# Squares summed by TensorE in rounds, the inverse root read from PSUM, conv1 two tiles behind conv0, and dt in fp32 column groups

### What is the reference?

```python
mod = (c @ ada_w[l] + ada_b[l])[:, None, :]
shift_mix, scale_mix, gate_mix, shift_mlp, scale_mlp, gate_mlp = jnp.split(mod, 6, axis=-1)
h = rms_norm(x, norm_mix_g[l]) * (1.0 + scale_mix) + shift_mix
(da_q, da_k, da_v, sw_q, sw_k, sw_v, ssm_z, ssm_xbc, ssm_dt, gate_logits) = _split(h @ w_in[l], IN_SPLITS)
...
# in mamba2_ssd: a causal convolution of 4 taps over xbc, silu, and
dt = jax.nn.softplus(dt_raw.astype(jnp.float32) + dt_bias.astype(jnp.float32))
A = -jnp.exp(A_log.astype(jnp.float32))
```

### What does the change do?

- The squares go into three buffers and into two partial sums. TensorE takes the first partial sum (tiles 0 to 3), the second (4 and 5) and the last two tiles, whose sum comes in halves, in three rounds against a 128x128 tile of ones, into PSUM; ScalarE takes the root from PSUM directly.
- The spread 1/rms is no longer copied to SBUF: the scaling reads it from PSUM. Scaling and both splits work on halves of 512 tokens.
- conv1 follows conv0 two tiles behind.
- dt: the eight steps with split weights (hi and lo) inside the loop are gone. Two parts of fp32 matmuls in four column groups of 32, on the scaled tiles before the shift is added, take their place, one ahead of conv0's last tile and one after conv1; eight matmuls with one column compute the shift's share, which is added when ScalarE copies the sum.
- The x tiles are loaded ahead of the parameters, weight units 2 and 3 have buffers of their own from the start, and the window table is loaded at unit z10. The lambda dot products and the negative mask move on VectorE from ahead of conv(0) to after conv(1).

```diff
+            def square_round(i, src):
+                for c in range(NB):
+                    if c % 4 == 0:
+                        pe.wait_ge(*((S["sq_used"], 3 + i) if i < 2 else (S["sq_sum"], 1 + c // 4)))
+                    mm = pe.matmul(square_sums[:, c], src[:, c * P:(c + 1) * P], ones[:], start=i == 0 and c % 4 == 0,
+                                   stop=i == 2 and c % 4 == 3)
+                mm.then_inc(S["sq_fed"], 1)
+
             pe.wait_ge(S["ready"], 2)
-            pe.wait_ge(S["sq_used"], KT)
-            for c in range(NB):
-                mm = pe.matmul(ms[:, c:c + 1], maps[:, 2, c * P:(c + 1) * P], ones[:, 0:1], start=True, stop=True)
-            mm.then_inc(S["ms_ready"], 1)
+            for i in range(3):
+                square_round(i, partial_sums[i % 2])
...
-            def dt_window(ks):
...
-                for k in ks:
-                    for t, x in enumerate((h_hi, h_lo)):
-                        for a in (0, HALF):
-                            mm = pe.matmul(tr[0:2 * HEADS, a:a + HALF], w_dt[:, k].rearrange("p a h -> p (a h)"),
-                                           x[:, k, a:a + HALF], start=k == 0 and t == 0, stop=k == KT - 1 and t == 1)
...
+            def dt_part(b):
+                pe.wait_ge(S["x_scaled"], 2 * KT)
+                pe.wait_ge(S["wdt_in"], 16)
+                for a in (0, HALF):
+                    for i in range(MIX_GROUPS):
+                        k, g = b * MIX_GROUPS + i, 32 * i
+                        mm = pe.matmul(tr[g:g + 32, a:a + HALF], w_dt[:, k, :], area[:, k, a:a + HALF],
+                                       start=b == 0, stop=b == 1, tile_position=(0, g))
+                mm.then_inc(S["dt_summed"], 1)
...
             for k in range(KT):
-                if k + 2 < KT:
-                    mix_rows(k + 2)
+                if k == KT - 1:
+                    dt_part(0)
                 columns_job("conv0", whole, window_ready, range(k, k + 1))
-                if k + 2 < KT:
-                    mix_turn(k + 2)
-                columns_job("conv1", whole, None, range(k, k + 1))
-                dt_window(range(k, k + 1))
+                if k + LOOK < KT:
+                    mix_rows(k + LOOK)
+                if k >= CONV_LAG:
+                    columns_job("conv1", whole, None, range(k - CONV_LAG, k - CONV_LAG + 1))
+                if k + LOOK < KT:
+                    mix_turn(k + LOOK)
+            columns_job("conv1", whole, None, range(KT - CONV_LAG, KT))
+            dt_shifts()
+            dt_part(1)
             columns_job("conv2", whole, None, first_half)
...
             def x_scaled(k):
 
                 dve.wait_ge(S["mix_gain"], k + 1)
-                stt(out=area[:, k, :], in0=area[:, k, :], scalar=a_mix[:, k:k + 1], in1=rstd, op0=ALU.mult, op1=ALU.mult
-                    ).then_inc(S["x_scaled"], 1)
+                for n in range(2):
+                    half = slice(n * HALF, (n + 1) * HALF)
+                    dve.wait_ge(S["root_spread"], n + 1)
+                    stt(out=area[:, k, half], in0=area[:, k, half], scalar=a_mix[:, k:k + 1], in1=rstd[:, half],
+                        op0=ALU.mult, op1=ALU.mult).then_inc(S["x_scaled"], 1)
...
-            mix_gain(0)
-            mix_gain(1)
-            dve.wait_ge(S["rstd_ready"], 2)
-            x_scaled(0)
-            x_scaled(1)
-            h_low(0)
-            lo(1)
-            h_low(1)
-            for k in range(2, KT):
+            for k in range(KT):
                 mix_gain(k)
                 x_scaled(k)
+                if k in (0, CONV_LAG):
+                    lo(k // CONV_LAG)
                 h_low(k)
             split[0] = 2
-            dve.wait_ge(S["lam_in"], 16)
-            for q in range(2):
-                v = ybuf[:, 2 * q * HD:2 * (q + 1) * HD]
...
             conv(0)
             conv(1)
+            dve.wait_ge(S["con_in"], 16)
+            own.mark(ts(negmask[:], tri, -1.0, -NEG, ALU.add, ALU.mult))
+            dve.wait_ge(S["lam_in"], 16)
+            for q in range(2):
+                v = ybuf[:, 2 * q * HD:2 * (q + 1) * HD]
...
             ada_after("conv1")
```

More of the change, by code:

```diff
@@ L103 @@
 MIX_GROUPS = 4
+CONV_LAG = 2
+LOOK = 2
 ADA_AFTER = {"conv1": 4, "conv2": 2, "conv3": 3, "conv4": 2, "conv5": 3, "conv6": 2, "conv7": 2, "C": 2, "conv8": 2, "conv9": 2,
@@ L137 @@
 C_C = C_VALID + NB
-C_ALL = C_C + KT
-K_ID, K_TRI, K_LOW, K_SUM, K_SEL, K_ALL = 0, P, 2 * P, 3 * P, 3 * P + HEADS, 3 * P + HEADS + 1
+C_SEL = C_C + KT
+C_ALL = C_SEL + 1
+K_ID, K_TRI, K_LOW, K_SUM, K_ALL = 0, P, 2 * P, 3 * P, 3 * P + HEADS
 CHANNEL_TILES = 16
@@ L189, in build @@
         eps = sb("eps", [P, 1])
-        w_dt = sb("w_dt_parts", [P, KT, 2, HEADS], F32R)
+        dt_shift = sb("dt_shift", [P, 1])
         mod = sb("mod", [P, MODS])
@@ L208, in build @@
         low = con[:, K_LOW:K_LOW + P]
-        sum_parts = con[0:2 * HEADS, K_SUM:K_SUM + HEADS]
-        group_rows = con[:, K_SEL:K_SEL + 1]
+        sum_parts = con[:, K_SUM:K_SUM + HEADS]
+        group_rows = par[:, C_SEL:C_SEL + 1]
         c_sb = par[:, C_C:C_C + KT]
@@ L229, in build @@
         mod_columns = ms[:, 2 * P:2 * P + MODS]
-        rstd = maps[:, 0, :]
-        mix_buffers = [swb[:], bias[:], raw[:, 2], raw[:, 3]] + [ring[:, n] for n in range(ADA_RING)]
+        rstd = tr[:]
+        square_sums = acc[1][:].rearrange("p (c x) -> p c x", c=NB)
+        squares = [maps[:, 0], maps[:, 1], xtok[:]]
+        partial_sums = [maps[:, 2], gates[:, 2]]
+        w_dt = ybuf[:, HALF:HALF + 2 * KT * HEADS].rearrange("p (k h) -> p k h", k=KT)
+        dt_shift_sum = st[:, HALF - 1:HALF]
+        mix_buffers = [swb[:], bias[:], gates[:, 0], gates[:, 1]] + [ring[:, n] for n in range(ADA_RING)]
         S = {}
-        for name in """par_in con_in lam_in wdt_in x_in0 x_in1 x_in2 x_in3 x_in4 x_in5 x_in6 x_in7
+        for name in """par_in id_in con_in lam_in wdt_in x_in0 x_in1 x_in2 x_in3 x_in4 x_in5 x_in6 x_in7
             mix_in0 mix_in1 mix_in2 mix_in3 mix_in4 mix_in5 mix_in6 mix_in7 raw_in0 raw_in1 raw_in2 raw_in3
@@ L239, in build @@
             hi_ready lo_pool lo_dve unit_done v_done turn_done acc_free0 acc_free1
-            dve_own ready lam_dots lam_exps sq_ready sq_used ms_ready ms_taken root_ready root_inverted root_spread rstd_ready x_scaled root_loaded
-            ada_step ada_sum ada_cols mix_fed mix_rows mix_cols mix_taken mix_gain h_hi_ready h_low wdt_split dt_summed dt_saved
+            dve_own ready lam_dots lam_exps sq_ready sq_used sq_sum sq_fed root_ready root_inverted root_spread x_scaled root_loaded
+            ada_step ada_sum ada_cols mix_fed mix_rows mix_cols mix_taken mix_gain h_hi_ready h_low dt_summed dt_shift_taken dt_saved
             edge_done tap_done b_own_ready turned tok_ready xd_ready state_done state_saved
@@ L323, in ada_piece, with x_tiles, weights @@
                 sp.dma_start(ring[:, slot, :], ada_in[p]).then_inc(ada_s[slot], 16)
-            sp.dma_start(par[:], par_in).then_inc(S["par_in"], 16)
-            for k in range(KT):
-                sp.dma_start(area[:, k, :], x_in[k]).then_inc(x_in_s[k], 16)
-            sp.dma_start(con[:], con_in).then_inc(S["con_in"], 16)
-            sp.dma_start(ybuf[:, 0:4 * HD], lam_in).then_inc(S["lam_in"], 16)
[L330 to L340, removed]
+            def x_tiles(ks):
+                for k in ks:
+                    sp.dma_start(area[:, k, :], x_in[k]).then_inc(x_in_s[k], 16)
+            def weights(n):
+                sp.dma_start(raw_unit(n), w_in[n]).then_inc(raw_loaded(n)[0], 16)
+            x_tiles(range(0, 4))
+            sp.dma_start(par[:], par_in).then_inc(S["par_in"], 16)
+            sp.dma_start(con[:, K_ID:K_ID + P], con_in[:, K_ID:K_ID + P]).then_inc(S["id_in"], 16)
+            x_tiles(range(4, KT))
+            for q in range(MIX_PIECES):
+                mix_piece(q)
+                if q in (1, 5):
+                    weights(q // 4)
+                if q == 7:
+                    sp.dma_start(con[:, P:K_ALL], con_in[:, P:K_ALL]).then_inc(S["con_in"], 16)
+                    sp.dma_start(ybuf[:, HALF:HALF + 2 * KT * HEADS], dt_in).then_inc(S["wdt_in"], 16)
+            weights(2)
+            weights(3)
+            sp.dma_start(ybuf[:, 0:4 * HD], lam_in).then_inc(S["lam_in"], 16)
             piece = 0
@@ L352, in _ @@
                 sp.dma_start(raw_unit(n), w_in[n]).then_inc(raw_loaded(n)[0], 16)
+                if n == UNIT["z10"]:
+                    sp.wait_ge(S["x_scaled"], 2 * KT)
+                    sp.dma_start(maps[:, 0:2, :].rearrange("p a t -> p (a t)"), sw_tab).then_inc(S["sw_tab_in"], 16)
                 for _ in range(due.get(n, 0)):
@@ L466, in _ @@
             pe.wait_ge(S["root_inverted"], 1)
-            pe.wait_ge(S["con_in"], 16)
+            pe.wait_ge(S["id_in"], 16)
             for c in range(NB):
@@ L476, in window_ready @@
             def window_ready(k):
-                pe.wait_ge(S["h_low"], k + 1)
```

(123 more changed lines are left out.)

### What does the profiler show before the change?

One profiled execution on the slowest core, in us unless ns is written; L12 is line 12 of the kernel. 1 busy time (PEld: TensorE's weight loads), 2 busy tenths in 40 slices (PEclk: granted clock), 3 DMA queues, 4 the chain that ended last, 5 costly groups with the idle time before them and its releaser, 6 DMA issues.

```text
span 581.7 us, 7085 instructions; the slowest of 8 cores (574.8 to 581.7 us)
## 1 busy us (share of the span) xinstructions
PE 510.1 (88%) x2738; PEld 416.7 (72%) x2738; DVE 416.9 (72%) x420; ACT 286.7 (49%) x374; POOL 197.0 (34%) x77
## 2 busy tenths in 40 slices
PE   0579959999999999999799999997968778888985
PEld 0457738878889888888588887776856667767764
DVE  3455568868886949937737645477498879999995
ACT  4342432362612115645324567375845577777762
POOL 0000050373642417703112013022563435556562
PEclk9989989999999999999899999998999979999998
DMA  7992174365552543439465026176599858889960
GB/s 238 332 325 97 71 249 171 114 248 181 181 181 109 186 177 109 145 125 286 156 230 184 33 80 226 56 229 220 168 298 347 265 176 273 269 292 326 318 255 36
DMA packets 32145, 115.79 MB, mean 199 GB/s; under 512 B 3568, under 2 KB 4080, under 8 KB 31984
## 3 DMA queue, kind: packets, MB, share of 16 engines
q1 hardware_dynamic: 31104, 111.93, 56.6%
q10 hardware_dynamic: 1008, 3.41, 1.7%
HBM read 114.80 MB, written 0.52 MB: 198 GB/s over the span
## 4 chain that ended last, share of the span: by engine, by line
PE 58%; DVE 25%; DMA 5%; POOL 4%; ACT 3%; issue 3%; SPq 1%; ACTq 0%; DVEq 0%
PE acc L400 21%; PE acc L419 14%; DVE w_lo L1257 10%; PE acc L732 8%; POOL w_lo L367 4%; DMA area<-x_t 2%; DVE ring L1304 2%; PE st L500 2%; ACT w_hi L889 2%; DMA raw<-w_stream 1%; PE st L765 1%; PE st L443 1%; DVE ring L1307 1%; DVE ring L1752 1%; DMA ring<-ada_pieces 1%
## 5 line engine op out<-in xcount | busy, mean ns | idle before, releaser
L367 POOL TENSOR_TENSOR w_lo<-raw,w_hi 128x1024 fp32r<-128x1024 f32 x54 | 143.7, 2672 | 329.7 <-ACT w_hi L889 329.7
L889 ACT ACTIVATE w_hi<-raw 128x1024 fp32r<-128x1024 f32 x100 | 104.5, 1058 | 54.0 <-DMA raw<-w_stream 23.3
L419 PE MATMUL acc<-w_hi,h_hi 128*128 128x512 f32 x256 | 106.2, 415 | 18.0 <-DVE w_lo L1257 10.0
L419 PE MATMUL acc<-w_hi,h_lo 128*128 128x512 f32 x256 | 102.0, 399 | 0.0
L419 PE MATMUL acc<-w_lo,h_hi 128*128 128x512 f32 x256 | 102.0, 398 | 0.0
L1257 DVE TENSOR_TENSOR w_lo<-raw,w_hi 128x1024 fp32r<-128x1024 f32 x46 | 75.3, 1656 | 22.8 <-ACT w_hi L889 22.7
L400 PE MATMUL acc<-h_hi,w_hi 128*128 128x512 f32 (+1 forms) x240 | 78.2, 402 | 14.4 <-DVE area L1376 7.1
L400 PE MATMUL acc<-h_lo,w_hi 128*128 128x512 f32 (+1 forms) x240 | 75.3, 390 | 0.0
L419 PEld LDWEIGHTS acc<-w_hi,h_hi 128*128 128x128 f32 x256 | 49.5, 194 | 35.5 <-issue 17.4
L400 PE MATMUL acc<-h_hi,w_lo 128*128 128x512 f32 (+1 forms) x240 | 74.9, 388 | 0.0
L400 PEld LDWEIGHTS acc<-h_hi,w_hi 128*128 128x128 f32 x240 | 44.5, 194 | 24.2 <-issue 9.3
(11 more groups left out here) (281 smaller groups left out, 752.4 us busy)
## 6 DMA issues: line engine op xcount, KB each, us to landing
raw<-w_stream SPq DMA_DIRECT2D x100, 512.0 KB, 5.2
ring<-ada_pieces SPq DMA_DIRECT2D x32, 512.0 KB, 5.5
area<-w_stream SPq DMA_DIRECT2D x30, 512.0 KB, 6.3
maps<-w_stream SPq DMA_DIRECT2D x16, 512.0 KB, 6.3
area<-x_t SPq DMA_DIRECT2D x8, 512.0 KB, 9.6
ring<-mix_pieces SPq DMA_DIRECT2D x8, 512.0 KB, 13.6
swb<-w_stream SPq DMA_DIRECT2D x8, 512.0 KB, 6.8
raw<-mix_pieces SPq DMA_DIRECT2D x4, 512.0 KB, 13.9
```

Of the source, the lines that this page charges most:

```text
L367: pool.tensor_tensor(w_lo[:, n % SPLIT], raw_unit(n), w_hi[:, n % SPLIT].bitcast(F32), ALU.subtract).then_inc(S["lo_pool"], 1)
L419: mm = pe.matmul(result(name)[:, 0:HALF], tile_of(x, k), wt[:, n % SPLIT, w], start=i == 0 and kk == 0 and t == 0, stop=n == units[-1] and ...
L889: act.activation(w_hi[:, n % SPLIT], raw_unit(n), ACT.Copy).then_inc(S["hi_ready"], 1)
```

### How long did it take before?

| what | value |
|---|---|
| time, median of 3 runs | 584.87 us (584.12 to 584.97) |
| the profiled execution's own time | 583.76 us |
| its span on the slowest core | 581.7 us |
| TensorE busy | 510.1 us, 88% of the span |
| VectorE busy | 416.9 us, 72% |
| TensorE in the stretch 0 to 20 us | 0.00 us busy |
| TensorE in the stretches 70 to 80 and 80 to 90 us | 8.07 and 6.26 us busy |
| granted clock, 80 to 90 us | 0.66 of full speed |
| spans of the eight cores | 574.8 to 581.7 us |

### What was expected?

The prediction took the first 107 us as a single chain, with TensorE busy for most of every stretch behind it. Gains of 2.5 + 3.4 + 5.0 + 1.0 less 3.0 make 8.9 us, giving 576.0 us, range 571.5 to 581.0.

### What happened to the run time?

The kernel now needs 1.4% less time.

The change takes the kernel from 584.88 us to 577.03 us. The ratio is 0.9861, with a 95% interval of 0.9835 to 0.9887, so 1.4% faster. The profiled execution took 576.5 us, with a span of 574.2 us on its slowest core.

A forecast was written before the change was run, and what follows sets the result against it.

The forecast's parts named there:

- The start: Before the first conv0 matmul: two early rounds of squares and work in halves bring that matmul 2.5 us sooner.
- the 6.0 us for the accumulator wait: Before conv2: lagging conv1 and dt's second part fill TensorE's 5.67 us idle time, gaining 5.0 us plus 1.0 us of clock.
- dt's form: In the tile loop: eight dt steps, 7.4 us, go; their replacement costs about 4.0 us, so 3.4 us are gained.
- The 3.0 us to be given back: Middle of conv3: two lambda products, 2.42 us each, now between conv(1) and dt, return 3.0 us as a wait.
- The slower side: In dt: column groups run one after another, 16 us in place of 4, kernel 588 us; slower by over 0.2%: 0.06.

### Why was the prediction right, and where it was not?

The prediction was 576.0 us with a range of 571.5 to 581.0 us; the kernel took 577.03 us instead of 584.88 us. That the total came so close was luck: two large errors cancelled.

**The main cause of the gain is the earlier start.** The first conv0 matmul starts 6.3 us sooner (30.5 against 36.8 us, medians over the cores), and everything from there to the middle of conv3 hangs on it. With the early start taken back alone, the kernel took 0.14% more than before the change and 8.9 us more than after it, for a start that was 8.4 us later than after the change. So the rest of the change is worth about 1.3 us of the 7.85 (an estimate from that run, whose start was 2.1 us later than before the change and whose time was 0.8 us higher).

The trace shows why so little is left of the rest. Between the first conv0 matmul and the moment when VectorE takes conv0, the loop became 4.3 us shorter (35.1 against 39.4 us), so that VectorE is 10.6 us ahead there. TensorE takes dt 10.2 us sooner, but after a wait, and then runs at the lower clock: at the second half of conv3 it is 8.4 us ahead, and 7.4 us at the transpose behind it.

**The start was mis-sized: predicted 2.5 us, measured 6.3 us.** ScalarE starts on the root 1.8 us sooner (22.8 against 24.6 us, medians), which is what the early rounds over the squares and the root read in PSUM gave. The rest came between the root and the scaling, in two parts. The matmuls there, one group of mix rows and the spread of 1/rms, are the same in both kernels, but took 1.1 and 2.05 us in place of 1.9 and 3.6 us: 2.4 us. And before the change the scaling of tile 0 also waited for tile 1's adaLN gain, since VectorE computed both gains first: 2.2 us. The prediction looked at matmuls and tile halves and missed both. With that order alone taken back the scaling and the first conv0 matmul started 2.3 us later, and the kernel took 2.3 us more. The faster matmuls were not tested by a run of their own; the traces show that TensorE had been at work since 14.0 us when it came to them, and before the change only since 20.8 us.

**The step that failed is the 6.0 us for the accumulator wait** (5.0 us of idle time and 1.0 us of clock). The prediction counted the end of TensorE's idle time in front of conv2 as time gained. That wait went as predicted: 5.67 us became none. But it was not where the time is set. dt comes by a second chain that begins at conv0's end: ScalarE's and GpSimd's split of a weight unit frees a buffer, the next weight load and behind it four adaLN pieces are issued, these land, VectorE sums them, and only then makes dt. From the taking of conv0 to the taking of dt this chain was 29.0 us long before and 29.4 us after (medians), so it moved with conv0's end and not with the wait. TensorE came to conv3 14.1 us sooner, and left it 7.4 us ahead. The difference is a wait for dt of 4.1 us where there had been 0.4, and a clock of 1.2 GHz in the stretch behind it (the short matmuls between dt and conv3 took 3.4 us in place of 1.7, the stretch from there to the transpose 7.9 us in place of 6.8). With conv1 back in step with conv0, a wait of 2.11 us before conv2 returned and the kernel took only 1.0 us more, not distinguishable from nothing.

**dt's form: predicted 3.4 us, worth 2.5 us.** The replacement's price was right, 1.85 and 1.90 us for the two parts where 4.0 us in all were estimated from the columns per us of the mix rows. With dt's steps back in the loop the kernel took 2.5 us more (0.6 to 4.3 us). In that run the loop became 2.4 us longer where seven steps less one part are 4.6 us of TensorE work: in the first tiles TensorE has slack, above all in its clock, in which such steps cost nothing.

**The 3.0 us to be given back came about, larger, and for another reason.** The prediction blamed two lambda products of 2.42 us each, which the change moved from ahead of the taps to a place between the taps and dt. They took 0.22 us in the new place, and with them put ahead of the taps again the time was the same (ratio 0.9855 against 0.9861). What holds dt is the four adaLN pieces: with only their sums moved behind the steps that make dt, the wait of 4.1 us was gone, the clock stayed at 2.4 GHz there, and the kernel took 3.5 us less than after the change. In the kernel after, VectorE stands idle for 2.2 to 5.5 us in front of and between the sums while the pieces land, on each core 0.1 us less than TensorE waits for dt.

**The slower side did not occur.** The prediction feared that dt's column groups run one after another (16 us, 588 us in all). A part of 8 matmuls of 512 columns took 1.85 us, so 4096 columns at 2.2 per ns, about the rate of the 128-column groups.

In sum the start was 3.8 us too small in the prediction, the accumulator term about 5 us too large, and the other two within 1 us. The measured pieces (6.3, 1.0 and 2.5 us, less 3.5) add up to 6.3 us and not to 7.85: they come from runs in which one thing at a time was taken back, with intervals of some us, and such pieces need not add up. When the adaLN sums were moved, conv3's second half gained 5.9 us and the end 3.5 us; most of the difference went into a new wait of 3.5 us at the third transpose, where ScalarE's and VectorE's work was not ready, and the lower clock behind it.

### What carries over to other kernels?

Ahead of a matmul loop, look at the order of small steps on each in-order engine: one gain computed for a tile that is not yet needed held the whole loop by 2.3 us, more than the rewritten reduction gave up to the root (1.8 us). Before counting an idle stretch of TensorE as gain, find the next place where it meets another engine, and follow that engine's chain back to where it starts; time won in front of a chain that does not get shorter turns into a wait, and the wait can cost the clock as well. A duration taken from a row is that instruction's time in its old surroundings: look at what the neighbours were doing before carrying it to a new place. And where the metric is the slowest core, look at the last core beside the median: the landing of the adaLN pieces spread the cores by some 4 us, and a change that takes this spread away gains more on the last core than on the middle one.

### What did the runs show of the hardware that was not expected?

A product of 128x64 elements on VectorE took 2.42 us in one place and 0.22 us in another. In the kernel before, GpSimd was splitting weights over the same stretch (timeline, 68 to 78 us):

```profile
72.21 4.91 POOL L367 TENSOR_TENSOR w_lo<-raw,w_hi 128x1024 fp32r<-128x1024 f32 x2 [71.76 <-ACT w_hi L889]
72.42 2.43 DVE L1359 CUSTOM_DVE_ANT_0 ybuf<-ybuf 128x64 f32<-128x64 f32 x1
74.78 0.08 DVE L1359 DVE_READ_ACCUMULATOR2_ANT lam<- 128x1 f32 x1
```

Each of the two products lasted about as long as one of GpSimd's two splits. All eight cores show this. In the kernel after (76.90 us, GpSimd idle since 73.4 us) and in the run with the products ahead (started before GpSimd did at 63.21 us) they took 0.22 us. One step of the dt chain behaves the same way: of six equal steps with two SBUF inputs, five took 0.30 us and the one that started at 92.24 us, while GpSimd's split ran from 91.92 to 94.41 us, took 2.32 us. The taps, which read one input from PSUM, took 3.92 us for three both with GpSimd at work (67.65 us) and nearly without (72.93 us, where GpSimd ended at 73.38 us). But a step with only one tensor input in SBUF was held as well: the first step of an adaLN sum (L1336) took 0.49 us at 81.90 us, and 2.37 us on core 6 at 98.00 us, while GpSimd's split ran from 97.73 to 100.10 us. The Trainium skill, page "GPSIMD Engine Reference", section "Specifications", says that GpSimd's SBUF interfaces are shared with VectorE and that contention concerns VectorE instructions with two SBUF inputs or in a 2-port perf mode; the trace agrees for two inputs, and whether the step with one input ran in such a mode no run shows. No run here took GpSimd's work away from under such an instruction and left all else in place, so the cause rests on these coincidences.

The same matmuls took about twice as long when they were TensorE's first work. Of the three rounds over the squares in the kernel after, 16 instructions each, the first took 3.75 us and the third 2.04 us; the spread of 1/rms, also 16 instructions, took 3.62 us before the change (median), where TensorE had begun at 20.8 us, and 2.05 us after it, on every core. The granted clock reads 1.00 in all of these stretches, so this column does not show the difference, and what caused it was not tested.
